# First two blocks in two groups of four heads, square sums ahead of the projection

## What was changed

The first two blocks of stage P run as heads 0 to 3 of both blocks, then heads 4 to 7 of both. The second block's tokens are asked for at once behind the last piece of the modulation weights, and each head's weights from head 2 on wait for the landing of those before. The square sums of a job are issued ahead of the next projection instead of behind it, and the tables of the preparation are set anew. The wait that frees hTp names the last head's job. At the start of stage C ScalarE squares three pieces and VectorE five, among the four copies of the states out of PSUM, ahead of the constants of the key gates. In the loop of GpSimd the middle tap of the convolution goes ahead of the loads of the output weights.

```diff
--- before.py
+++ after.py
@@ -124,11 +124,11 @@
         prep_of_pre = {b: p for p, (k, b) in enumerate(preps) if k == "pre"}
         prep_of_own = {b: p for p, (k, b) in enumerate(preps) if k == "own"}
         P_CTX = [p for p, (k, b) in enumerate(preps) if k == "ctx"][0]
-        sq_jobs = {1: [4, 4, 4, 4, 5, 5, 5, 5], 2: [8, 8, 8, 9, 9, 9, 10, 10], 3: [12, 12, 13, 13, 14, 14, 15, 15], 4: [17, 17, 17, 17, 18, 18, 18, 18],
-                   5: [20, 20, 21, 21, 22, 22, 23, 23], 6: [25, 25, 26, 27, 28, 28, 29, 30], 7: [34, 34, 35, 35, 36, 36, 37, 37]}
-        rs_job = {p: sq_jobs[p][KD - 1] + 2 for p in sq_jobs}
-        ma_jobs = {1: [7, 7, 7, 7, 7, 7, 7, 7], 2: [12, 12, 13, 13, 14, 14, 15, 15], 3: [17, 17, 18, 18, 19, 19, 20, 20], 4: [21, 21, 21, 21, 22, 22, 22, 22],
-                   5: [25, 25, 26, 27, 28, 28, 29, 30], 6: [32, 32, 33, 34, 34, 35, 36, 37], 7: [39, 40, 40, 41, 42, 43, 43, 44]}
+        sq_jobs = {1: [1, 1, 1, 1, 1, 1, 1, 1], 2: [8, 8, 9, 9, 10, 10, 11, 11], 3: [12, 12, 13, 13, 14, 14, 15, 15], 4: [18, 18, 18, 18, 19, 19, 19, 19],
+                   5: [21, 21, 22, 22, 23, 23, 24, 24], 6: [26, 27, 28, 28, 29, 30, 31, 31], 7: [34, 34, 35, 36, 36, 37, 37, 38]}
+        rs_job = {p: sq_jobs[p][KD - 1] + 1 for p in sq_jobs}
+        ma_jobs = {1: [2, 2, 2, 2, 2, 2, 3, 3], 2: [12, 12, 13, 13, 14, 14, 15, 15], 3: [16, 16, 17, 17, 18, 18, 19, 19], 4: [20, 20, 21, 21, 22, 22, 23, 23],
+                   5: [25, 25, 26, 27, 28, 28, 29, 30], 6: [32, 33, 34, 34, 35, 36, 37, 37], 7: [39, 40, 41, 42, 43, 43, 44, 45]}
         cx_order = [6, 7, 1, 3, 5]
         cx_jobs = [1, 2, 3, 4, 8, 9, 10, 11, 13, 14]
 
@@ -154,7 +154,8 @@
             return hTc[:, j, :] if kind == "ctx" else hTp[(NBP - 1 - b) % 2][:, j, :]
 
 
-        jobs = [(h, 0, hTp[k % 2], 512, k, True) for k in range(NBP - 1) for h in range(NH)]
+        jobs = [(h, 0, hTp[k % 2], 512, k, True) for hs in (range(NH // 2), range(NH // 2, NH)) for k in range(2) for h in hs]
+        jobs += [(h, 0, hTp[k % 2], 512, k, True) for k in range(2, NBP - 1) for h in range(NH)]
         for h in range(NH + 1):
             if h < NH:
                 jobs.append((h, 0, hTp[(NBP - 1) % 2], 512, NBP - 1, True))
@@ -241,9 +242,9 @@
             e.dma_start(out=lbl[:].rearrange("p a b c -> p (a b c)"), in_=lbl_d[:, :]).then_inc(S["d_lbl"], 16)
             e.dma_start(out=onw[:], in_=onw_d[:, :]).then_inc(S["d_misc2"], 16)
             e.dma_start(out=convw[:].rearrange("p a b -> p (a b)"), in_=convw_d[:, :]).then_inc(S["d_misc2"], 16)
-            e.wait_ge(S["d_pa2"], 16)
+            e.wait_ge(S["d_ss7"], 16)
             load_x(1)
-            e.wait_ge(S["d_pa5"], 16)
+            e.wait_ge(S["d_pa4"], 16)
             for p in [2, 3, 4, 5, 6, 7, 8]:
                 load_x(p)
 
@@ -305,6 +306,8 @@
                     e.wait_ge(S["d_zb"], 16)
                 if n >= 2:
                     e.wait_ge(S["a_sg"], n - 1)
+                for p, j in at_job(sq_jobs, n - 1):
+                    ssq(p, j)
                 for j in range(KD):
                     if h == 0 and k < NBP:
                         prepared(e, prep_of_pre[NBP - 1 - k], j)
@@ -315,8 +318,6 @@
                     mm = e.matmul(pb[n % 2][:, 0:N], lhsT=wpa[:, h, 0, j, :] if d == 0 else wzb[:, h, j, :], rhs=hT[:, j, 0:N],
                                   start=(j == 0), stop=(j == KD - 1))
                 mm.then_inc(S["p_z"], 1)
-                for p, j in at_job(sq_jobs, n - 1):
-                    ssq(p, j)
                 if own:
                     if n == 0:
                         e.wait_ge(S["d_pv0"], 16)
@@ -355,7 +356,7 @@
                 if j == 0:
                     kind, b = preps[p]
                     if kind == "pre" and b < NBP - 2:
-                        e.wait_ge(S["p_v"], NH * (NBP - 2 - b))
+                        e.wait_ge(S["p_v"], vidx(job_at[(NH - 1, 0, NBP - 3 - b)]) + 1)
                     if kind == "ctx":
                         e.wait_ge(S["v_gx"], 10)
                 if p == 0:
@@ -501,11 +502,11 @@
             keys(NJ - 1)
             keys_copy(NJ - 2)
             keys_copy(NJ - 1)
+
+        def states_copy(e, d, g):
             e.wait_ge(S["p_P"], NJ)
-            for d in range(2):
-                for g in range(2):
-                    e.tensor_copy(out=Sst[:, 8 * g:8 * g + 8, :].rearrange("p (h d) c -> p d h c", d=2)[:, d],
-                                  in_=pb[4 + 2 * d + g][:, :].rearrange("p (h c) -> p h c", c=128)).then_inc(S["v_S"], 1)
+            e.tensor_copy(out=Sst[:, 8 * g:8 * g + 8, :].rearrange("p (h d) c -> p d h c", d=2)[:, d],
+                          in_=pb[4 + 2 * d + g][:, :].rearrange("p (h c) -> p h c", c=128)).then_inc(S["v_S"], 1)
 
         def stageP_pool(e):
             def load_pa(h):
@@ -515,8 +516,7 @@
             e.dma_start(out=wpa[:, 0, 0].rearrange("p b c -> p (b c)"), in_=wpa_d[0, :, 0:KD * 128], max_dma_last_dim=4096).then_inc(S["d_pa0"], 16)
             e.wait_ge(S["d_ss7"], 16)
             e.dma_start(out=wpa[:, 0, 1].rearrange("p b c -> p (b c)"), in_=wpa_d[0, :, KD * 128:2 * KD * 128], max_dma_last_dim=4096).then_inc(S["d_pv0"], 16)
-            for h in range(1, 4):
-                load_pa(h)
+            load_pa(1)
             def forget(n):
                 h, d, hT, N, k, own = jobs[n]
                 if n == 0:
@@ -535,9 +535,10 @@
 
             for n in range(NJ):
                 h, d, hT, N, k, own = jobs[n]
-                if n < 4:
-                    load_pa(4 + n)
                 forget(n)
+                if n < 6:
+                    e.wait_ge(S[f"d_pa{n + 1}"], 16)
+                    load_pa(n + 2)
                 if n > 0 and jobs[n - 1][4] < NBP:
                     carried(n - 1)
                 if n == 9:
@@ -686,8 +687,11 @@
 
             def ssq(j):
                 if j == 0:
-                    e.wait_ge(S["v_S"], 4)
-                e.wait_ge(S["v_sq"], j + 1)
+                    e.wait_ge(S["v_S"], 1)
+                if j < 3:
+                    e.wait_ge(S["a_sqx"], KD * NPREP + j + 1)
+                else:
+                    e.wait_ge(S["v_sq"], j - 2)
                 e.matmul(OO[:, :], lhsT=ones_b[:], rhs=sq0[j], start=(j == 0), stop=(j == KD - 1)).then_inc(S["p_sq"], 1)
 
             def proj(kind, i, w, b):
@@ -847,6 +851,9 @@
 
         def stageC_act(e):
             after_stageP(e)
+            for j in range(3):
+                loaded(e, NPREP, j)
+                e.activation(out=sq0[j], in_=x0[:, j, :], func=AF.Square).then_inc(S["a_sqx"], 1)
 
             def squares(t):
                 e.wait_ge(S["p_o"], t + 1)
@@ -990,6 +997,19 @@
 
         def stageC_dve(e):
             after_stageP(e)
+
+            def squares0(j):
+                loaded(e, NPREP, j)
+                e.tensor_tensor(out=sq0[j], in0=x0[:, j, :], in1=x0[:, j, :], op=ALU.mult).then_inc(S["v_sq"], 1)
+
+            squares0(3)
+            squares0(4)
+            states_copy(e, 1, 1)
+            for j in range(5, KD):
+                squares0(j)
+            states_copy(e, 0, 0)
+            states_copy(e, 0, 1)
+            states_copy(e, 1, 0)
             e.tensor_scalar(out=homl[:], in0=oml[:], scalar1=0.5, scalar2=None, op0=ALU.mult).then_inc(S["v_hl"], 1)
             e.tensor_scalar(out=nhoml[:], in0=oml[:], scalar1=-0.5, scalar2=None, op0=ALU.mult).then_inc(S["v_hl"], 1)
             e.wait_ge(S["g_const"], 8)
@@ -1095,10 +1115,6 @@
                 e.wait_ge(S["a_rstd"], NPREP + 1)
                 e.tensor_tensor(out=x0[:, j, :], in0=x0[:, j, :], in1=rs[:], op=ALU.mult).then_inc(S["v_mu"], 1)
 
-            def squares0(j):
-                loaded(e, NPREP, j)
-                e.tensor_tensor(out=sq0[j], in0=x0[:, j, :], in1=x0[:, j, :], op=ALU.mult).then_inc(S["v_sq"], 1)
-
             def affine0(j):
                 e.wait_ge(S["v_mu"], KD * NPREP + j + 1)
                 e.tensor_scalar(out=hT_own[:, 0, j, :], in0=x0[:, j, :], scalar1=gvec[:, j, 0:1], scalar2=modsb[:, j, 0:1],
@@ -1153,9 +1169,6 @@
                     sum_scores(t, 1)
                 if n >= 1:
                     states_F(n - 1)
-                if n == 0:
-                    for j in range(KD):
-                        squares0(j)
                 if P1:
                     scans(n, 0)
                 if CV:
@@ -1335,6 +1348,12 @@
                     load_wc((s - 2) // 4 + 1)
                 if n >= 1:
                     states_F(n - 1)
+                if CV:
+                    e.wait_ge(S["v_u"], m + 1)
+                    if m > 0:
+                        e.wait_ge(S["g_yc"], m)
+                    e.tensor_scalar(out=acc[:], in0=u[:], scalar1=convw[:, 1, m // 4:m // 4 + 1], scalar2=0.0,
+                                    op0=ALU.mult, op1=ALU.add).then_inc(S["g_acc"], 1)
                 if s == U1 - 3:
                     e.wait_ge(S["p_q"], U1 - 4)
                     e.wait_ge(S["d_kG"], 16 * (s - 2))
@@ -1346,12 +1365,6 @@
```

(6 more changed lines are left out.)

## The computation

```python
# D_MODEL 1024, BATCH 4, SEQ 4096, CTX_LEN 256, 8 heads of 128, CHUNK 64
def chunk_scan(q, k, v, logf, s0):            # per head, step by step:
    # S_t = diag(f_t) S_{t-1} + k_t v_t^T,  o_t = S_t^T q_t
    ...
def reference(x, c, ctx, ...):
    shift, scale, gate = jnp.split(jax.nn.silu(c) @ w_ada[l] + b_ada[l], 3, axis=-1)
    h = rmsnorm(x, norm_w[l]) * (1.0 + scale[:, None]) + shift[:, None]
    hc = rmsnorm(ctx, norm_w[l]) * (1.0 + scale_c) + shift_c
    p = h @ w_in[l]
    pc = hc @ w_in[l, :, :HG_COLS]
    ...                                       # f = lb + (1 - lb) * sigmoid(z), k = 1 - f
    oc, s_f, s_b = bidir_scan(qc, kcf, kcb, vc, gcf, gcb, s0, s0)     # context: the start states
    o, _, _ = bidir_scan(q, kf, kb, v, gf, gb, s_f, s_b)
    y_hg = hgrn_out(o, p[..., 4 * HG_WIDTH:HG_COLS], hg_onorm_w[l], x.dtype)
    y_cv = conv_branch(p[..., HG_COLS:], conv_w[l], grid=True)
    y = jnp.concatenate([y_hg, y_cv], axis=-1) @ w_out[l]
    return rmsnorm(x + gate[:, None] * y, final_norm_w)
```

## Baseline

| | |
|---|---|
| time, median of 3 runs | 952.38 us |
| the profiled execution's own time | 952.61 us |
| its span (slowest core, core 0) | 951.6 us |
| spans of the 8 cores | 939.8 to 951.6 us |
| granted TensorE clock, core 0 | 0.976 of full speed |
| TensorE (PE) busy | 894.1 us, 94% |
| VectorE (DVE) busy | 669.6 us, 70% |
| ScalarE (ACT) busy | 540.7 us, 57% |
| GpSimd (POOL) busy | 374.4 us, 39% |
| DMA, bytes in packets | 87.99 MB |

### One profiled run, no edit

One profiled execution on the slowest core, in us unless ns is written; L12 is line 12 of the kernel. 1 busy time (PEld: TensorE's weight loads), 2 busy tenths in 40 slices (PEclk: granted clock), 3 DMA queues, 4 the chain that ended last, 5 costly groups with the idle time before them and its releaser, 6 DMA issues.

```text
span 951.6 us, 21943 instructions; the slowest of 8 cores (939.8 to 951.6 us)
## 1 busy us (share of the span) xinstructions
PE 894.1 (94%) x6548; PEld 517.5 (54%) x6548; DVE 669.6 (70%) x1277; ACT 540.7 (57%) x915; POOL 374.4 (39%) x563
## 2 busy tenths in 40 slices
PE   7887998988899999999999999999999989699997
PEld 3754766765545555555555555555555545344443
DVE  1765777787796888878777778778778767444534
ACT  4336678776475566656666666566566656223222
POOL 0221322232324355354355364453553543433442
PEclk9989999999989999999999999999999999799999
DMA  8896588331302143143142143142142062634443
GB/s 260 228 195 154 153 180 176 79 110 47 134 12 95 23 74 51 24 73 52 23 74 51 24 72 52 29 69 56 23 81 49 18 105 47 150 94 158 136 156 111
DMA packets 62997, 87.99 MB, mean 92 GB/s; under 512 B 37537, under 2 KB 37537, under 8 KB 61857
## 3 DMA queue, kind: packets, MB, share of 16 engines
q1 hardware_dynamic: 48066, 57.22, 20.8%
q0 software_dynamic: 14816, 29.36, 18.8%
HBM read 99.15 MB, written 8.39 MB: 113 GB/s over the span
## 4 chain that ended last, share of the span: by engine, by line
PE 68%; DMA 8%; DVE 7%; issue 6%; ACT 6%; POOL 4%; SPq 1%; DVEq 0%; ACTq 0%; POOLq 0%
PE pb L696 42%; PE pb L835 6%; PE pb L703 5%; PE pb L327 4%; PE pb L315 3%; DMA s_wpa<-w_pa 3%; DMA s_wzb<-w_ss 3%; PE pb L733 1%; DMA s_ktF<-s_kh 1%; DVE s_xt L408 1%; DVE s_Ep L456 1%; POOL s_wh L1359 1%; POOL s_fp L528 1%; ACT s_hT_own L958 1%; POOL s_hT_own L1359 1%
## 5 line engine op out<-in xcount | busy, mean ns | idle before, releaser
L696 PE MATMUL pb<-s_hT_own,s_wh 128*128 128x512 bf16 x1024 | 241.7, 380 | 0.7 <-DVE s_cgt L1124 0.6
L696 PE MATMUL pb<-s_hT_own,s_wc 128*128 128x512 bf16 x1024 | 241.8, 385 | 0.4 <-DVE s_u L1164 0.2
L696 PEld LDWEIGHTS pb<-s_hT_own,s_wc 128*128 128x128 bf16 x1024 | 99.4, 99 | 114.0 <-issue 9.1
L696 PEld LDWEIGHTS pb<-s_hT_own,s_wh 128*128 128x128 bf16 x1024 | 97.8, 98 | 108.7 <-issue 3.0
L1304 POOL TENSOR_TENSOR s_ymixT<-s_acc,s_cgt 128x512 bf16<-128x512 f32 x32 | 40.7, 1271 | 211.6 <-DVE s_acc L1132 211.6
L528 POOL TENSOR_SCALAR s_fp<-s_sgp,s_noml 128x512 f32<-128x512 f32 (+1 forms) x48 | 43.5, 905 | 146.5 <-ACT s_sgp L389 136.0
L907 ACT ACTIVATE s_sg<-pb 128x512 f32<-128x512 f32 x64 | 38.2, 597 | 88.5 <-PE pb L696 88.3
L315 PE MATMUL pb<-s_hTp,s_wpa 128*128 128x512 bf16 x256 | 67.7, 404 | 14.1 <-DMA s_wpa<-w_pa 7.8
L894 ACT ACT_TABLE_LOAD x32 | 41.1, 1283 | 68.0 <-PE pb L696 68.0
L1313 POOL TENSOR_SCALAR s_sg<-s_sg,s_nhoml,s_homl 128x512 f32<-128x512 f32 x64 | 54.1, 846 | 39.2 <-ACT s_sg L907 32.2
L1011 DVE SCALAR_TENSOR_TENSOR s_UF<-s_UF,s_rF,pb 128x128 f32<-128x128 f32 x120 | 41.7, 347 | 39.1 <-POOL s_SpF L1279 19.2
(11 more groups left out here) (184 smaller groups left out, 1708.1 us busy)
## 6 DMA issues: line engine op xcount, KB each, us to landing
s_wh<-w_hd POOLq DMA_DIRECT2D x8, 1280.0 KB, 11.0
s_xt<-x_pre SPq DMA_DIRECT2D x16, 512.0 KB, 10.7
s_wc<-w_cv POOLq DMA_DIRECT2D x8, 1024.0 KB, 9.8
s_xt<-x_own SPq DMA_DIRECT2D x16, 512.0 KB, 4.3
s_hT_own<-x_res SPq DMA_DIRECT2D x11, 512.0 KB, 3.9
out<-s_wc SPq DMA_DIRECT2D x10, 512.0 KB, 2.7
s_ymixT<-w_ga SPq DMA_DIRECT2D x8, 512.0 KB, 7.9
s_wpa<-w_pa POOLq DMA_DIRECT2D x7, 512.0 KB, 20.6
```

The lines of the kernel that those rows point to most:

```text
L696: mm = e.matmul(bank[:, :], lhsT=w[:, j, :], rhs=hT_own[:, b, j, :], start=(j == 0), stop=(j == KD - 1))
```

## On the chip

New time over old: 1.014, so slower.

The changed kernel took 966.07 us (median; 965.44 to 967.07) where the kernel before took 952.38 us in the same comparison: a ratio of 1.014, 95% interval 1.0117 to 1.0163. It is slower by 13.7 us, against a forecast of 944 us (933 to 955). In some executions the cores of one or both halves of the chip show a lower granted clock and the time is longer; medians, differences and ratios here leave these out (with the one of 1090.62 us counted in, the median before is 953.47 us), but on the chip of the last two experiments all executions were like that.

A forecast was written before the change was run, and what follows sets the result against it. It gave most of the span to TensorE, with the change acting where TensorE waits: 952.4 - 4 (weights) - 2.5 (second block) - 3 (second stage) + 1 (square sums) = 944 us, range 933 to 955.

The forecast's parts named there:

- each request waits for the one before to land: First jobs of the first stage: with tokens ahead of head 1, the rest of the weight waits stays at jobs 1 to 3.
- TensorE's 7.8 us of waits for weights: First eight jobs: five waits for w_pa; with four heads due by job 4 instead of eight, 4 us were to go.
- The prediction's case for a loss: First stage: single weight loads take 9 us or more behind 2 MB of tokens, head 3 after 75 us, sums stall: 957 us.
- the wait for the second block: Job 8: this wait and the half clock behind it move into DMA-bound time, a gain of 2.5 us.
- four projections at half clock: Behind the wait at job 8: four projections read as 2.70 us, against a full-clock eight at 1.89; part of the 2.5 us.
- The square sums ahead of the projection: Square sums of the jobs: some 1.7 us less slack, so 1 us was taken back.
- The second stage: Start of the second stage: squares split between ScalarE and VectorE, less the wait for the key gates; counted as 3 us gained.
- the 5 to 7 of the prediction: Start of the second stage: with squares split and moved between copies, TensorE can go on 5 to 7 us earlier.
- the right chain for the loss: Start of the second stage: key gate constants come 2 us later, and ScalarE waits for the gates before freeing the next banks.

The follow-up runs named there:

- the last two experiments: Square sums ahead with new tables alone, against the kernel before: 973.59 us; heads 1 to 3 asked for at once, against all landing waits out: 972.08 us.

## Looking back

### Why the prediction was wrong

It forecast a gain of 8.4 us; the kernel lost 13.7 us (966.07 against 952.38 us, ratio 1.014, 1.0117 to 1.0163). The first stage, a row of jobs of one head and one block of 512 tokens each, became 14.5 us longer.

**The main cause: waits for a landing in the queue of an engine that computes.** In the new kernel GpSimd waits for the weights of head n + 1 to land before it asks for those of head n + 2, between the forget gate of job n and the carry of the job before. On the slowest core it stood 11.23 us and 9.49 us at such waits, for heads 5 and 6, not needed until jobs 9 and 10. They lasted so long because the landing of head 4 had just released 5 MB of tokens: these two loads took 14.4 and 11.6 us, the one before 5.2 us. The sigmoid of ScalarE waits for the carry (11.40 and 11.01 us), the copy of v stands behind the sigmoid, and TensorE waited 7.41 and 5.98 us for the copy and ran the v projections behind at half clock (3.57 us instead of 1.95). With only the last two of these waits taken out, the kernel took 951.72 us, 14.3 us less, although heads 6 and 7 then took longer to land (18.2 and 19.4 us); with all six out 949.82 us, 16.2 us less and 0.9967 (0.9954 to 0.9981) of the kernel before. The Trainium skill, "DMA: Bandwidth & Descriptors", "Anatomy of one DMA — SWDGE (gpsimd) path", says that "DMA engines do not wait on semaphores": the sequencer of the engine that issues the transfer does the waiting. The trace agrees, with those 11.23 us of idle GpSimd.

**The step that failed** is that "each request waits for the one before to land" was priced as a delay of the weights alone: of TensorE's 7.8 us of waits for weights 4 were to go, "the rest stays as waits at jobs 1 to 3". It left out who does the waiting, GpSimd, and what stands behind it, the carry: the 13.4 us of waits for the copy of v and the half clock behind them have no term in the sum. The 4 us did not come either: the waits put down to weights went from 8.9 to 10.0 us on the slowest core of each kernel (in the changed kernel all at jobs 0 to 2), and with no landing wait left core 1 still had 7.0 us of them. The prediction's case for a loss, 957 us, had the right suspect, single requests, at 9 us or more each, but put the loss into the late arrival of head 3, after 75 us. The loads of heads 1 to 7 took 16.9, 5.6, 5.3, 5.2, 14.4, 11.6 and 5.4 us, head 3 had landed by 72.48 us, when head 4 was asked for, and the loss came in jobs 6 and 7, which lacked no weight.

**The new order of the jobs (heads 0 to 3 of the first two blocks, then heads 4 to 7 of both) was to save the wait for the second block (2.5 us).** (The prediction read four projections at half clock there; the row it names is four of the eight matmuls of one projection.) The new order moves that wait. The second block's tokens, squares and sums now fall into jobs 1 to 3: the v projection of job 0 waited 6.54 us for its weights, which shared the DMA engines with 2 MB of tokens, and job 4 began 13.5 us later than before even with no landing wait left (76.7 against 63.2 us), to be level by job 8 (92.5 against 91.4). With the tokens asked for behind head 1 instead, job 1 was 6.5 us earlier and job 2 3.0 us later, 951.28 us in all; with the weights asked for at once the first stage ended 0.8 us later. The Trainium skill, "DMA: Bandwidth & Descriptors", "Queues, rings and completion order", has each DMA engine take turns between the queues that have work, packet by packet. The trace agrees so far as loads on two queues slow each other: on the slowest core a weight request of GpSimd landed in 16.9 us beside the second block's tokens, which SyncE asks for, and in 5.2 us with no tokens in flight.

**The square sums ahead of the projection were to cost 1 us and won 3.5.** With them and the new tables alone the first stage ended at 242.3 us, 245.8 before. The argument was less slack for each sum. TensorE does wait as long in all as before: from job 16 to the second stage its waits are 13.0 us, 12.7 before. What it had no term for is the clock. The waits come in smaller pieces, the one of 3.2 us for squares that the kernel before had around job 20 is gone, and the granted clock of that stretch is 1.00 instead of 0.96, so that the same work keeps TensorE busy for 94.5 us instead of 101.7; of that gain 3.8 us are lost again ahead of job 16, for which no run shows the cause. With the new order and its requests without landing waits added, the first stage ended at 242.7 us: the sums and tables are all that the change brings the first stage once nothing blocks GpSimd.

**The second stage was to win 3 us and won none.** The first convolution projection did come earlier, by 4.2 us and not the 5 to 7 of the prediction (11.2 us behind the first projection instead of 15.4). The prediction named the right chain for the loss, ScalarE held by the key gates, but mis-sized it. It put the constants 2 us later, and the gates behind them do start 1.7 us later; but the two gates take 1.51 us instead of 4.25 (a time that it read as that of the constants), so they end 1.0 us earlier. ScalarE's copy of v, which frees the bank that TensorE needs next, came only 0.7 us earlier, so TensorE waited 3.86 us there. With the second stage's part alone the kernel took 952.35 us, 0.9991 (0.9981 to 1.0001) of the kernel before.

Summed at the start of the second stage (means of the cores): the last two landing waits 15.4 us, the four before them 2.2, the sums ahead -3.5, the rest +0.4 make the 14.5 us by which it comes later. The last two terms are differences between single profiles, which repeat to some 0.4 us.

### What to carry to other kernels

Before a wait is put into an engine's queue, list what else that queue does behind it and who waits for that: a landing wait on an engine that also computes can stop the whole chain, at a moment when nobody needs the data. A transfer that is to be paced is better paced by the place of its request in the program, which cost nothing here against asking for all at once (job 4 at 76.7 us against 77.2), than by a wait. Count the clock with the waits: here nearly the same sum of waits in smaller pieces went with 7.2 us less of busy time. And an early wait that goes because the work was reordered is a gain only if what then stands in its place is counted too: here tokens needed by job 4 instead of job 8 took back all that the weights needed later had given.

### What the runs showed of the hardware

The same 512 KB of weights took from 5.2 to 16.9 us to land on one core of the changed kernel, by what else was in flight. Idle stretches of 6 to 7 us were followed by projections at the lower of TensorE's two clocks (1.2 instead of 2.4 GHz): 3.57 us for 32 matmuls that take 1.95, so each cost some 1.6 us beyond itself. The first convolution projection shows the reverse: with the stops between the square sums gone, the same eight matmuls took 1.89 us instead of 3.57. From job 16 to the second stage nearly the same sum of waits (13.0 and 12.7 us) went with a granted clock of 1.00 in the kernel with the sums ahead, where the longest wait for squares was 1.0 us, and of 0.96 in the kernel before, where it was 3.2 us; that the shorter waits are the reason is argued from this.
